# New places for search rounds, sums of squares and group evacuations in the plan of a hybrid decoder layer

## The diff under test

The table of rounds for each unit is replaced (48 rounds before and after). In the second `aq` unit the rounds stand ahead of the scaling of `ak`. For `dk`, `dq` and `dv` the evacuation is put into the pair that follows the group's last unit, behind the transposes of probabilities.

```diff
@@ -106,11 +106,11 @@
 
     plan = [("ln_cols",)] + [("x", t) for t in range(NT)] + [("xT", k) for k in range(KT)]
 
-    def unit(name, n):
+    def unit(name, n, evac=True):
 
         ks = tuple(range(KT)) if name == "misc" else (2 * n, 2 * n + 1)
         plan.append(("main", UNITS.index((name, ks))))
-        if ks[-1] == k_tiles(name)[-1]:
+        if evac and ks[-1] == k_tiles(name)[-1]:
             plan.append(("evac", name))
 
     unit("misc", 0)
@@ -121,7 +121,7 @@
         unit("iq", n)
     plan.extend([("kiT",), ("gcum",)])
     search = [("topk", qb, i, 16) for qb in range(1, NT) for i in range(16)]
-    rounds = {"ak": (0, 0, 4, 2), "aq": (4, 3, 4, 4), "av": (5, 4, 3, 2), "dk": (3, 3, 3, 1), "dq": (1, 0, 1, 0),
+    rounds = {"ak": (0, 0, 4, 0), "aq": (4, 4, 8, 0), "av": (4, 3, 3, 3), "dk": (3, 3, 3, 1), "dq": (1, 1, 1, 1),
               "dv": (1, 0, 0, 0), "ag": (0, 0, 0, 0)}
 
     def seek(name, n):
@@ -142,9 +142,9 @@
         unit("aq", n)
         if n == 0:
             plan.append(("root", "ak"))
+        seek("aq", n)
         if n == 1:
             plan.append(("scale", "ak"))
-        seek("aq", n)
     plan.extend([("kT", j) for j in range(4)])
     plan.append(("norm", "aq"))
 
@@ -152,10 +152,12 @@
 
         return max(s[1] for s in plan if s[0] == "main") + AHEAD
 
-    def pair(p):
+    def pair(p, evac=None):
 
         if p:
             plan.extend([("pt", 2 * p - 2), ("pt", 2 * p - 1)])
+        if evac:
+            plan.append(("evac", evac))
         if p < PAIRS:
             plan.append(("qk", p))
         else:
@@ -180,18 +182,18 @@
         seek("av", n)
 
     for n in range(4):
-        unit("dk", n)
-        pair(n + 2)
+        unit("dk", n, evac=False)
+        pair(n + 2, "dk" if n == 3 else None)
         plan.append(("second_lo", plan_unit()))
         seek("dk", n)
     for g, before, first in (("dq", "dk", 6), ("dv", "dq", 10), ("ag", "dv", 14)):
         for n in range(4):
             if (g, n) == ("ag", 3):
                 plan.append(("fourbanks",))
-            unit(g, n)
+            unit(g, n, evac=(g == "ag"))
             plan.append(("conv", before, n))
             if (g, n) != ("ag", 3):
-                pair(first + n)
+                pair(first + n, g if n == 3 else None)
                 plan.append(("second_lo", plan_unit()))
             seek(g, n)
             if g == "ag":
```

## What the kernel has to compute

```python
hn = rms_norm(h, ln_w[layer])
proj = hn @ w_in[layer]
(aq, ak, av, ag, iq, ik, iw, dq, dk, dv, dz, db, da) = jnp.split(proj, split_points, axis=-1)
q_a = rms_norm(aq.reshape(B, L, ATT_HEADS, ATT_HEAD_DIM), attn_q_norm_w[layer])
k_a = rms_norm(ak.reshape(B, L, ATT_HEADS, ATT_HEAD_DIM), attn_k_norm_w[layer])
...
s = jnp.einsum("bqhd,bsd->bqhs", qib, k_idx)
score = jnp.einsum("bqhs,bqh->bqs", jax.nn.relu(s), wb)
_, idx = lax.top_k(score, topk)
...
p = jax.nn.softmax(logits, axis=-1)
o = jnp.einsum("bhqk,bqkhd->bqhd", p, v_sel.astype(jnp.float32))
...
qkv = jax.nn.silu(causal_depthwise_conv(jnp.concatenate([dq, dk, dv], axis=-1), dn_conv_w[layer]))
```

## The kernel as it stood

| what | value |
|---|---|
| median of 3 runs | 402.0 us (400.47 to 403.35) |
| profiled execution | 400.23 us, span 398.5 us |
| busy of the span: TensorE, VectorE, ScalarE, GpSimd | 94%, 61%, 47%, 51% |
| TensorE busy, 104 to 113 us and 121 to 131 us | 7.20 of 9.00 us, 6.71 of 10.00 us |
| TensorE's granted clock, 121 to 131, 131 to 141, 141 to 148 us | 0.94, 0.72, 1.00 |
| VectorE busy, 104 to 113 us and 171 to 179 us | 8.45 of 9.00 us, 7.16 of 8.00 us |

### Its profile

The page is one execution under the profiler, slowest core; times in us unless marked ns, Lnnn a source line. Parts: engine busy times, 40 slices in busy tenths (PEclk is TensorE's granted clock), DMA queues, the critical chain, the costliest instruction groups (busy, mean ns, idle before and its releaser), DMA issues.

```text
span 398.5 us, 8011 instructions
## 1 busy us (share of the span) xinstructions
PE 374.3 (94%) x3082; PEld 298.8 (75%) x3082; DVE 244.8 (61%) x542; ACT 189.0 (47%) x370; POOL 204.4 (51%) x177
## 2 busy tenths in 40 slices
PE   8899999998976899999899999999999688999996
PEld 8589776687855677777577777888787566899875
DVE  1824336859998578897779757779762025235432
ACT  5854535535163233535583585476577123334410
POOL 3558243089077345646656776669669423202410
PEclk9999999999999699999999999999999899999999
DMA  8653311113112211221111123122112610000022
GB/s 263 209 175 105 108 53 54 53 53 108 53 53 68 92 53 55 64 95 54 53 54 53 54 60 96 58 54 106 53 54 93 229 58 5 2 2 2 26 81 105
DMA packets 17205, 30.53 MB, mean 77 GB/s; under 512 B 3416, under 2 KB 3856, under 8 KB 17168
## 3 DMA queue, kind: packets, MB, share of 16 engines
q1 hardware_dynamic: 17168, 30.02, 24.1%
HBM read 27.92 MB, written 2.10 MB: 75 GB/s over the span
## 4 chain that ended last, share of the span: by engine, by line
PE 67%; DVE 18%; issue 6%; ACT 3%; POOL 2%; DMA 2%; SPq 0%; ACTq 0%; DVEq 0%; POOLq 0%
PE bank L654 41%; PE bank L673 6%; PE bank L763 4%; DVE arena L1259 4%; PE bank L617 3%; DVE small L1258 3%; PE bank L780 2%; DVE arena L1341 2%; PE bank L744 2%; DVE arena L1279 2%; POOL rstd L1492 2%; PE bank L880 2%; DMA arena<-in_x 2%; PE bank L860 1%; DVE arena L1248 1%
## 5 line engine op out<-in xcount | busy, mean ns | idle before, releaser
L1486 POOL TENSOR_TENSOR w_lo<-w_raw,w_hi 128x512 fp32r<-128x512 f32 (+1 forms) x89 | 120.6, 1376 | 77.9 <-ACT w_hi L938 77.6
L943 ACT ACTIVATE arena<-bank 128x512 f32<-128x512 f32 (+4 forms) x91 | 46.0, 535 | 79.4 <-PE bank L617 29.1
L654 PE MATMUL bank<-w_hi,in_hi 128*128 128x512 f32 x160 | 66.4, 415 | 5.5 <-POOL w_lo L1486 4.8
L654 PE MATMUL bank<-in_hi,w_hi 128*128 128x512 f32 (+2 forms) x168 | 66.7, 397 | 0.9 <-ACT arena L943 0.6
L654 PE MATMUL bank<-in_lo,w_hi 128*128 128x512 f32 (+2 forms) x168 | 64.6, 385 | 0.1
L654 PE MATMUL bank<-in_hi,w_lo 128*128 128x512 f32 (+2 forms) x168 | 64.6, 384 | 0.0
L654 PE MATMUL bank<-w_lo,in_hi 128*128 128x512 f32 x160 | 63.2, 395 | 0.0
L654 PE MATMUL bank<-w_hi,in_lo 128*128 128x512 f32 x160 | 63.1, 394 | 0.0
L1574 POOL TENSOR_SCALAR arena<-arena,small 128x128 f32<-128x128 f32 (+3 forms) x32 | 36.1, 1138 | 52.2 <-DVE small L1324 52.1
L938 ACT ACTIVATE w_hi<-w_raw 128x1024 fp32r<-128x1024 f32 (+1 forms) x45 | 46.8, 1048 | 22.4 <-PE bank L654 18.2
L1341 DVE SCALAR_TENSOR_TENSOR arena<-arena,cols 128x512 f32<-128x512 f32 x36 | 41.6, 1156 | 1.3
(11 more groups left out here) (180 smaller groups left out, 551.6 us busy)
## 6 DMA issues: line engine op xcount, KB each, us to landing
w_raw<-in_w_in SPq DMA_DIRECT2D x36, 512.0 KB, 3.6
arena<-in_x SPq DMA_DIRECT2D x8, 512.0 KB, 4.9
w_raw<-in_w_out SPq DMA_DIRECT2D x8, 512.0 KB, 3.6
out<-arena SPq DMA_DIRECT2D x8, 256.0 KB, 2.0
w_raw<-in_w_in SPq DMA_DIRECT2D x1, 288.0 KB, 6.7
consts<-constants SPq DMA_DIRECT2D x1, 144.0 KB, 4.0
gate<-constants SPq DMA_DIRECT2D x1, 80.0 KB, 5.9
dnw<-in_dn_norm_w SPq DMA_DIRECT2D x1, 64.0 KB, 5.4
```

Of the source, the lines that this page charges most:

```text
L654: ins = nc.tensor.matmul(dst, a, b, start=(k == k_tiles(name)[0] and m == 0), stop=(k == k_tiles(name)[-1] and m == 2))
L943: nc.scalar.activation(dst, at_bank(key)[:, :] if src is None else src, func, **kw).then_inc(free(key), 1)
L1486: nc.gpsimd.tensor_tensor(w_lo[:, u % SPLIT_RING, c], w_raw[:, u % RAW_RING, c], w_hi[:, u % SPLIT_RING, c].bitcast(F32), ALU.subtract).th ...
```

## Forecast, written ahead of the run

Between about 77 and 131 us TensorE was taken to be fed by a four-engine chain in plan order. Gains of 8.0 (4.8 + 3.2), 2.1 and 1.6 us gave 11.7, less 1.7 discount: 392 us, range 388 to 397.5.

## Timing with the edit

The kernel now needs 2.5% less time.

The changed kernel takes 391.17 us (median of 4 runs, 390.95 to 391.24), the kernel before 401.91 us on the same chip (4 runs, 400.47 to 403.35). The ratio is 0.9752, with a 95% interval of 0.9715 to 0.9789, which is 8.5 to 11.5 us less. The profiled executions lie 9.1 us apart (spans of 389.4 and 398.5 us): that of before, 400.23 us, was shorter than each of its four timed runs.

What follows compares the result with a forecast made beforehand.

Steps and rivals of the forecast that it cites:

- Waits for `w_lo` go: Between about 77 and 131 us: TensorE's waits for the low weight split, 4.8 us in sum, vanish as VectorE's sums come earlier.
- VectorE comes 7.9 us earlier to the late copy: Before `dk`: 30 rounds instead of 33 (3.6 us) and 4.33 us idle filled, so TensorE's 3.2 us copy wait goes.
- The clock gives back up to 2.1 us: Behind the copy wait: 24 matmuls took 7.79 us against 5.67 later; without that wait up to 2.1 us returns.
- Evacuations behind the copies remove a wait of 1.6 us: Evacuations placed behind the copies of transposed probabilities remove a TensorE wait of 1.6 us.
- The discount of 1.7 us for the rounds that fall later: Three more rounds fall later, where VectorE has some idle time but not much; 1.7 us taken off the gain.
- The way to a slower time that was named: Three late rounds delay masked scores in the `dk` units; 8.0 us return as waits, two clock falls of 2.1 us: 406 us.

## Afterwards

### Why the prediction was right, and where a term was off

The main cause of the 10.7 us is the order of VectorE's queue between 78 and 131 us. Sums of squares stood behind search rounds, so ScalarE's weight splits and GpSimd's remainders came late, and TensorE waited 4.8 us for them; rounds also stood ahead of a copy of transposed probabilities, for which TensorE waited 3.2 us; and the clock fell behind that. With the rounds and the scaling in their new places and the evacuations as before, the stretch from the first `aq` unit to the second `dk` unit took 57.60 us instead of 67.95 (56.97 with the whole change). With the evacuations alone it took 68.18. Over the whole kernel part of this was given back by rounds that now fall later: without the evacuations' new place the median was 394.95 us, so that place is worth 3.8 us of the result, and 2.8 us alone.

- **Waits for `w_lo` go (forecast 4.8 us).** They fell to 0.3 us. That it was the place of the sums was shown by two kernels: with the sums moved and the number of rounds ahead of the late copy kept, the waits were 0.6 us; with three rounds fewer and the sums not moved, they stayed at 4.8 us.
- **VectorE comes 7.9 us earlier to the late copy, the first of transposed probabilities, ahead of the `dk` units (3.6 us of rounds, 4.33 us of idle time filled).** The copy started at 122.14 instead of 130.30 us, 8.2 us earlier, though VectorE now waited 0.52 us for TensorE there, and the wait of 3.2 us went. The idle time was on the path: with the scaling put back ahead of the rounds alone the kernel took 395.69 us, and the idle time was 4.34 us again. With the three rounds left ahead of the copy the wait was 3.3 us.
- **The clock gives back up to 2.1 us.** From the start of the first `dk` unit to that of the second there were 9.24 us before and 7.26 after, 2.0 us less; the granted clock over that unit's stretch was 0.72 before (131 to 141 us) and 1.00 after (121 to 131 us).
- **Evacuations behind the copies remove a wait of 1.6 us.** Alone they gave 2.1 us in their stage and 2.8 us by the medians (398.45 us). In the whole change that wait went too, but a wait of 1.3 us came one unit later.
- **The discount of 1.7 us for the rounds that fall later: this is the term that was mis-sized.** The sum was forecast as 11.7 us less 1.7. TensorE was 12.9 us ahead at the first `dv` unit, and 3.6 us were given back. Of three late rounds, one went to the last `av` unit and cost nothing that shows; the two in `dq` cost it all, as one kernel without them shows. Those units hold a convolution of some 4.6 us, two heads' scores and a round of 1.5 us on VectorE (9.01 of 10 us busy at 180 to 190 us). So the masked scores came late, behind them ScalarE's SiLU with its table load, behind that the copies, for which TensorE waited 1.3 us; and the granted clock fell, to 0.75 at 195 to 200 us. Only the round of the second `dq` unit (at 171.44 us) stands ahead of those masked scores; that of the fourth began at 188.61 us, behind them. The two were left out together, so the share of each is not shown. With those two rounds left out (so that one block keeps 16 keys fewer) the wait and the fall were gone, the stretch from the second `dk` to the third `dv` unit took 70.79 instead of 74.36 us, and the kernel 388.72 us. Four combinations of that stretch agree: 72.95 us without either part, 70.86 with the evacuations alone, 77.36 with the late rounds alone, 74.36 with both.

The fall of the clock can be seen within the first `dk` unit of the kernel before: matmuls began 0.43 us apart up to 136.43 us and 0.23 us apart from 136.72 us on (start us, us).

```profile
135.58 0.63 PE L654 MATMUL bank<-in_hi,w_lo 128*128 128x512 f32 x1
136.00 0.63 PE L654 MATMUL bank<-in_hi,w_hi 128*128 128x512 f32 x1
136.43 0.45 PE L654 MATMUL bank<-in_lo,w_hi 128*128 128x512 f32 x1
136.72 0.39 PE L654 MATMUL bank<-in_hi,w_lo 128*128 128x512 f32 x1
136.95 0.40 PE L654 MATMUL bank<-in_hi,w_hi 128*128 128x512 f32 x1
```

So 0.72 is a mean over time at both levels. The Trainium skill's page "TensorE: Matmul & The Clock Gate" (section "What's actually happening") names two states of the clock, 1.2 and 2.4 GHz. The trace agrees, with the two spacings of 0.43 and 0.23 us.

The predicted 392 us is 0.8 us above the measured 391.17, though a gain that was forecast 1.2 us too small (11.7 against 12.9) and a price that was forecast 1.9 us too small (1.7 against 3.6) offset each other in part, so the closeness of the number is partly luck. These sizes come from two traces, whose net of 9.3 us lies below the 10.7 us of the medians, as the profiled execution of before was a short one. Of the 1.2 us, 0.6 are the evacuations, worth 2.2 us up to the first `dv` unit (12.90 - 10.70) instead of 1.6. The way to a slower time that was named was late masked scores in the `dk` units, at 406 us; that sum put two falls of the clock on top of 402.0 us and left out the 1.6 us that the evacuations give either way. It did not come there: TensorE ran from 123 to 153 us with 29.94 of 30.00 us busy. It came in the `dq` units, at a price that the gain covered. That the three rounds could be put where they cost nothing, with all 48 kept, is not shown: no kernel here had both the short first stretch and 48 rounds with only two in `dq`.

### What to carry to other kernels

When engines walk through one plan in order, look for a small step that another engine waits for and that stands behind bulk work with time to spare. Here four sums of about 0.65 us each stood behind rounds, and exchanging two steps of the plan (the scaling and the rounds of one unit) was worth 4.5 us, 1.6 us of it by a fall of the clock. Follow the wait back through all queues: TensorE waited for GpSimd, GpSimd for ScalarE, ScalarE for VectorE, and in that stretch only VectorE's order was changed. Bulk work that is moved later has its price where it lands, so add up the busy time of the unit that takes it: two rounds of 1.5 us in units that were already nearly full cost 3.6 us with the fall of the clock, more than their own length.

The Trainium skill's page "Trainium Architecture — The Big Picture" (section "Inside one NeuronCore") says that each engine has its own instruction stream and that they meet only through semaphores. The traces agree: before the change ScalarE stood idle for 8.85 us ahead of one pair of squares until VectorE's sum released it, with a weight split behind it in its queue that TensorE needed.

### What the runs showed of the hardware that was not expected

A wait's length does not order what the clock takes behind it. Before the change TensorE waited 2.02 us ahead of the third `av` unit, and the unit lasted 5.72 us (113.22 to 118.94), as others did. With the scaling put back alone a wait of 2.17 us at the same place was followed by a unit of 7.36 us; a wait of 1.29 us in the changed kernel was followed by one of 6.53 us (195.75 to 202.28). Ahead of the last of them TensorE ran small matmuls of the attention between 190.4 and 195.8 us, with 3.71 of 5 us busy at 190 to 195 us.

What TensorE did before does not settle it either. With three rounds fewer ahead of the late copy and the sums not moved, TensorE's units from the first `aq` unit on began 0.34 to 0.37 us earlier than in the kernel before, and its waits ahead of the third and fourth `av` unit were 2.00 and 1.75 us, where they had been 2.02 and 1.73. Yet the fourth `av` unit lasted 7.32 us there and 5.73 us before the change. So nearly the same course of work was followed by a fall of the clock in one execution and by none in the other. The four executions of that kernel fit this: they took 393.56 to 397.10 us, with granted clocks over the span of 0.995 and 0.986 for the shortest and the longest. What decides was not tried.

ScalarE's change of tables took 1.28 us, and work went on at once: in the changed kernel the load began at 188.52 us, 0.03 us after the last exponential's sum, and the SiLU at 189.81 us. The Trainium skill's page "ScalarE: Activation LUTs" (section "What ACT_TABLE_LOAD costs") gives 1283 ns for the load, which agrees, and 1380 ns more for a drain, which this trace doesn't show; the measurement decides.
